# Page table, cached decays, first key pages and first rows of attention handled in the gated MLP

### What does this kernel compute?

```python
z = h @ w_in                     # q, k, v, f, u, gv and two gates
logf = log_sigmoid(f + b_f)
u = gelu(u); gv = layernorm(gelu(gv)) * ln_g + ln_b
gm = u * (tril(w_s) @ gv + b_s)                      # gated MLP, chunks of 128
# prompt attention: softmax(q k / 8 + cum_q - cum_k, causal) v
# new tokens, over the cached pages that page_table names:
k_past, v_past, lp = cache_k[page_table], cache_v[page_table], cache_logf[page_table]
suffix = cumsum(lp, reverse=True) - lp               # decay behind each cached key
s_past = q k_past / 8 + cn + suffix                  # joined with the new keys, softmax, v
```

### What was edited?

A class `Early` holds what attention needs first. Its buffers lie in the part of `z` that held q, k and v, which now lives on until attention ends. In `gmlp`, SyncE loads the page table, then the first eight key pages, and stores the suffix sums; GpSimd orders the table, gathers the cached log forget values and loads the first pair's rows of q, k and v; VectorE does the sixteen scans after the variances and the addition after `ws_new`; TensorE does the matmul of the pages' sums after the first third of u. In `attend` these steps are gone, the turning of the new tokens' q and k comes after the first three turns of the prompt's rows, the diagonal queries are copied in slot 0, and the small constants' chain goes to slot 1, the new keys' scores to slots 3 to 5.

```diff
+class Early:
+    KS, VS, QUADS = 8, 3, 4
...
+        self.k_pg = take(KS * DA).rearrange("p (a n) -> p a n", n=DA)
+        self.v_pg = take(VS * QUADS * DA).rearrange("p (a n) -> p a n", n=DA)
+        self.qka = take(2 * PT * RA).rearrange("p (w t n) -> p w t n", w=2, n=RA)
...
 def gmlp, SyncE:
+                sp.dma_start(early.table_in_order[:], io["page_table"]...).then_inc(early.table_in, 16)
                 sp.dma_start(ws[:], io["w_s"][0].rearrange("g t s -> t g s")).then_inc(loaded, 16)
...
+                sp.wait_ge(early.table_ready, 1)
+                pages = early.page_numbers(nc, 0)
+                for n in range(early.KS):
+                    early.load_key_page(sp, n, pages[n])
+                sp.wait_ge(early.later_ready, 1)
+                for a in range(2):
+                    rows = g.decays[a * PAGES:(a + 1) * PAGES].rearrange("u h (q k) -> h u q k", q=4)
+                    for h in range(H):
+                        sp.dma_start(rows[h], early.later[:, a, h, :]).then_inc(early.decay_out, 16)
                 sp.wait_ge(normed, NT)
 gmlp, GpSimd:
+                    pool.dma_start(early.page_rows[:], ...).then_inc(early.rows_in, 16)
+                pool.wait_ge(early.table_in, 16)
+                nc.gpsimd.tensor_copy(early.table[:]..., early.table_in_order[:]...).then_inc(early.table_ready, 1)
+                pool.wait_ge(early.rows_in, 16)
+                for a in range(2):
+                    pool.indirect_dma_start(early.lf_pages[:, a]..., None, io["cache_logf"][0]...,
+                                            bass.IndirectOffsetOnAxis(early.page_rows[:, a:a + 1], 0)).then_inc(early.lf_in[a], 16)
...
+                for which, src in enumerate((g.q_rows[0:SEQ, :], io["new_k_prompt"][0, 0]...)):
+                    pool.dma_start(early.qka[:, which, :, 2:2 + 2 * HD], src...).then_inc(early.qk_in[which], 16)
+                pool.dma_start(early.va, io["new_v_prompt"][0, 0]...).then_inc(early.v_rows_in, 16)
                 pool.wait_ge(fT_copied, 4)
 gmlp, TensorE:
                 product_u(0)
+                pe.wait_ge(early.set_up, 3)
+                pe.wait_ge(early.summed, 1)
+                pe.wait_ge(f_abs, 1)
+                nc.tensor.matmul(ps[:, 6, 384:384 + 2 * H], early.same_seq, early.page_sum...,
+                                 start=True, stop=True).then_inc(early.later_done, 1)
                 product_u(1)
 gmlp, VectorE:
                 last.then_inc(have_var, 1)
+                for a in range(2):
+                    dve.wait_ge(early.lf_in[a], 16)
+                    for h in range(H):
+                        last = v.tensor_tensor_scan(early.later[:, a, h, P - 2::-1], g.ones[:, 0:P - 1],
+                                                    early.lf_pages[:, a, P - 1:0:-1, h], 0.0, ALU.mult, ALU.add)
+                    last.then_inc(early.scanned, 1)
+                dve.wait_ge(early.scanned, 2)
+                v.tensor_tensor(early.page_sum, early.later[:, :, :, 0], early.lf_pages[:, :, 0, :], ALU.add)\
+                    .then_inc(early.summed, 1)
                 dve.wait_ge(f_exp, 1)
...
                 v.tensor_tensor(ws_new[:], ws_new[:], ..., ALU.mult).then_inc(wsT_ready, 1)
+                dve.wait_ge(early.later_done, 1)
+                v.tensor_tensor(early.later, early.later, ps[:, 6, 384:384 + 2 * H]..., ALU.add).then_inc(early.later_ready, 1)
                 dve.wait_ge(f_log, 1)
 attend, TensorE:
                 for x in first_qk:
                     qk_transposes(x)
-                pe.wait_ge(diag_ready, 2 * KC)
-                pe.wait_ge(new_copied, 1)
+                new_transposes()
                 for s in range(SLOTS + 1):
...
+                    if s == 0:
+                        pe.wait_ge(diag_ready, 2 * KC)
+                        pe.wait_ge(new_copied, 1)
                     if s < SLOTS:
                         sample_scores(s)
 attend, VectorE:
                         row_max(s)
+                    if s == 0:
+                        new_columns()
...
-                    if s == 0:
-                        for a in range(2):
-                            dve.wait_ge(lf_in[a], 16)
-                            for h in range(H):
-                                last = nc.vector.tensor_tensor_scan(later[:, a, h, P - 2::-1], ...)
...
+                    if s == 1:
+                        dve.wait_ge(consts, 5)
                         link(nc.vector.tensor_scalar(row_mod[:], row[:], DEC_S - 1, None, ALU.bitwise_and))
...
-                    if s == 1:
-                        dve.wait_ge(later_done, 1)
-                        nc.vector.tensor_tensor(later, later, ps[:, 7, 256:256 + 2 * H]..., ALU.add).then_inc(later_ready, 1)
-                    if s == 2:
+                    if s == 3:
                         dve.wait_ge(c_pe, 1)
...
-                gmlp(nc, io, g, ps, *u_and_f)
-        attend(nc, io, g, ps)
+                gmlp(nc, io, g, ps, *u_and_f, early)
+            attend(nc, io, g, ps, early)
```

More of the change, by code:

```diff
@@ L394, in _, with __init__, take, page_numbers @@
                 pool.wait_ge(out, 6 * 16)
-def gmlp(nc, io, g, ps, w_u, w_f, bf, u_in, f_in):
+class Early:
+    KS, VS, QUADS = 8, 3, 4
+    RA = 2 * HD + 4
+    def __init__(self, io, m, z_mem, z):
+        flat, used = z[:].rearrange("p a b t n -> p (a b t n)"), [0]
+        def take(n):
+            used[0] += n
+            return flat[:, used[0] - n:used[0]]
+        KS, VS, QUADS, RA = self.KS, self.VS, self.QUADS, self.RA
+        self.k_pg = take(KS * DA).rearrange("p (a n) -> p a n", n=DA)
+        self.v_pg = take(VS * QUADS * DA).rearrange("p (a n) -> p a n", n=DA)
+        self.qka = take(2 * PT * RA).rearrange("p (w t n) -> p w t n", w=2, n=RA)
+        self.va = take(PT * 2 * HD).rearrange("p (t n) -> p t n", t=PT)
+        self.same_seq = take(P)
+        self.page_sum = take(2 * H).rearrange("p (a h) -> p a h", a=2)
+        assert used[0] <= 3 * NT * 512
+        self.after_gv = flat[:, 3 * NT * 512:]
+        self.lf_pages = self.v_pg[:, 2 * QUADS:3 * QUADS, :].rearrange("p a n -> p (a n)")\
+            .rearrange("p (a k h) -> p a k h", a=2, h=H)
+        self.later = self.v_pg[:, QUADS:2 * QUADS, :].rearrange("p a n -> p (a n)").rearrange("p (a h k) -> p a h k", a=2, h=H)
+        self.table_in_order, self.table = (z_mem.sb(n, [1, DEC_B * PAGES], I32) for n in ("table_in_order", "table"))
+        self.page_rows = z_mem.sb("page_rows", [P, 2], I32)
+        self.table_in, self.table_ready, self.rows_in, self.lf_in = (m.sem("table_in"), m.sem("table_ready"), m.sem("rows_in"),
+                                                                     m.sems("lf_in", 2))
+        self.set_up, self.scanned, self.summed = m.sem("set_up"), m.sem("scanned"), m.sem("summed")
+        self.later_done, self.later_ready, self.decay_out = m.sem("later_done"), m.sem("later_ready"), m.sem("decay_out")
+        self.k_in, self.qk_in, self.v_rows_in = m.sems("k_in", KS), m.sems("qk_in", 2), m.sem("v_rows_in")
+        self.k_pool = io["cache_k"][0].rearrange("n p h d -> n p (h d)")
+        self.n_pool = io["cache_k"].shape[1]
+    def page_numbers(self, nc, s):
+        return nc.values_load_multi_w_load_instructions(
+            self.table[0:1, 4 * s:4 * s + 8], engines=(mybir.EngineType.SP,), min_val=0, max_val=self.n_pool - 1,
+            skip_runtime_bounds_check_because="the table names pages of the pool")[1]
+    def load_key_page(self, sp, n, page):
+        sp.dma_start(self.k_pg[:, n % self.KS, :], self.k_pool[bass.ds(page, 1)].rearrange("a p n -> (a p) n"))\
+            .then_inc(self.k_in[n % self.KS], 16)
@@ L400, in gmlp @@
+def gmlp(nc, io, g, ps, w_u, w_f, bf, u_in, f_in, early):
     UB = 4
@@ L426, in _ @@
             def _(sp):
+                sp.dma_start(early.table_in_order[:], io["page_table"].rearrange("b n -> (b n)")
+                             .rearrange("(a n) -> a n", a=1)).then_inc(early.table_in, 16)
                 sp.dma_start(ws[:], io["w_s"][0].rearrange("g t s -> t g s")).then_inc(loaded, 16)
@@ L453, in _ @@
                 nc.gpsimd.memset(f_one[:], 1.0).then_inc(masked, 1)
+                with nc.allow_non_contiguous_dma(reason="a page's number a partition"):
+                    pool.dma_start(early.page_rows[:], io["page_table"].rearrange("b n -> (b n)")
+                                   .rearrange("(a p) -> p a", p=P)).then_inc(early.rows_in, 16)
+                pool.wait_ge(early.table_in, 16)
+                nc.gpsimd.tensor_copy(early.table[:].rearrange("a (u q j) -> a u q j", q=4, j=early.QUADS),
+                                      early.table_in_order[:].rearrange("a (u j q) -> a u q j", q=4, j=early.QUADS))\
+                    .then_inc(early.table_ready, 1)
@@ new lines, in _ @@
+                pool.wait_ge(early.rows_in, 16)
+                for a in range(2):
+                    pool.indirect_dma_start(early.lf_pages[:, a].rearrange("p k h -> p (k h)"), None,
```

(144 more changed lines are left out.)

2 lines of the change are left out of this document (removed).

### What did one profiled run look like?

One profiled execution on the slowest core, in us unless ns is written; L12 is line 12 of the kernel. 1 busy time (PEld: TensorE's weight loads), 2 busy tenths in 40 slices (PEclk: granted clock), 3 DMA queues, 4 the chain that ended last, 5 costly groups with the idle time before them and its releaser, 6 DMA issues. The chain is left out here.

```text
span 1775.0 us, 32227 instructions
## 1 busy us (share of the span) xinstructions
PE 1496.3 (84%) x11799; PEld 949.9 (54%) x11799; DVE 705.0 (40%) x1187; ACT 392.4 (22%) x692; POOL 236.5 (13%) x250
## 2 busy tenths in 40 slices
PE   5999998964798999999679899998993299998955
PEld 3444444643566766667379899993442233332312
DVE  2111011834465656656444645533344311111119
ACT  1000001301243444434133333320011011110102
POOL 0000000011201001000031413211323001110031
PEclk8999999986899999999879999998996599999977
DMA  8343332014999999999345454536110759786644
GB/s 337 128 137 129 136 121 87 15 38 131 306 348 328 375 308 362 347 324 354 113 119 142 108 141 118 135 102 227 59 61 30 244 207 313 268 279 209 227 170 181
DMA packets 248303, 344.47 MB, mean 194 GB/s; under 512 B 20284, under 2 KB 150989, under 8 KB 248150
## 3 DMA queue, kind: packets, MB, share of 16 engines
q1 hardware_dynamic: 218024, 279.11, 47.7%
q0 software_dynamic: 15360, 48.88, 7.7%
q10 hardware_dynamic: 14784, 14.68, 2.5%
HBM read 522.77 MB, written 27.44 MB: 310 GB/s over the span
## 5 line engine op out<-in xcount | busy, mean ns | idle before, releaser
L322 PE MATMUL ps<-w_w,g_arena 128*128 128x512 f32 x512 | 228.3, 605 | 7.4 <-issue 3.9
L1403 PE MATMUL ps<-mix_x_hi,mix_w_hi 128*128 128x352 f32 x576 | 188.2, 327 | 20.3 <-DVE mix_x_lo L1367 17.3
L1403 PE MATMUL ps<-mix_x_hi,mix_w_lo 128*128 128x352 f32 x576 | 186.8, 324 | 0.0
L1403 PE MATMUL ps<-mix_x_lo,mix_w_hi 128*128 128x352 f32 x576 | 186.1, 323 | 0.0
L2071 PE MATMUL ps<-we_w_gu,ex_xT 128*32 128x512 f32 x1344 | 152.8, 606 | 15.8 <-DMA we_w_gu<-w_exp_up 12.3
L322 PEld LDWEIGHTS ps<-w_w,g_arena 128*128 128x128 f32 x512 | 97.5, 193 | 127.1 <-issue 125.8
L948 PE MATMUL ps<-g_ident,att_k_pg 128*128 128x128 f32 x1024 | 139.0, 279 | 30.8 <-DVE att_kT L1126 30.4
L948 PEld LDWEIGHTS ps<-g_ident,att_k_pg 128*128 128x128 f32 x1024 | 117.5, 143 | 54.1 <-issue 50.0
L1445 DVE TENSOR_TENSOR mix_w_lo<-mix_w_raw,mix_w_hi 128x1024 fp32r<-128x1024 f32 x73 | 125.8, 1754 | 33.9 <-ACT mix_w_hi L1430 25.5
L1266 ACT COPY att_kT<-ps 128x512 f32<-128x512 f32 x128 | 74.9, 585 | 251.0 <-PE ps L948 251.0
L1577 PE MATMUL ps<-mo_w_o,m_mT 128*128 128x512 f32 x256 | 114.3, 602 | 11.0 <-DMA mo_w_o<-w_o 11.0
(11 more groups left out here) (377 smaller groups left out, 1869.2 us busy)
## 6 DMA issues: line engine op xcount, KB each, us to landing
we_w_gu<-w_exp_gate SPq DMA_DIRECT2D x168, 512.0 KB
we_w_dn<-w_exp_down SPq DMA_DIRECT2D x84, 1024.0 KB
we_w_gu<-w_exp_up ACTq DMA_DIRECT2D x160, 512.0 KB
att_k_pg<-cache_k SPq DMA_DIRECT2D x256, 256.0 KB, 6.4
att_v_pg<-cache_v SPq DMA_DIRECT2D x256, 256.0 KB, 5.5
mix_w_raw<-w_in SPq DMA_DIRECT2D x49, 512.0 KB
g_arena<-w_ada SPq DMA_DIRECT2D x16, 1024.0 KB
y_rows<-g_arena POOLq DMA_DIRECT2D x21, 512.0 KB, 6.3
```

Source lines behind the costliest of these rows:

```text
L322: last = nc.tensor.matmul(ps[:, b, :], g.hT[:, k, t * P:(t + 1) * P], w[s][:, k, :], start=(k == 0), stop=(k == KD - 1))
L1403: last = nc.tensor.matmul(out, w[p][:, at], v[:, x, :], start=(i == 0 and k == 0), stop=(i == len(w_chunks) - 1 and k == 2))
```

### What were the times without the change?

| what | us |
|---|---|
| median of 3 runs | 1773.47 (1768.09 to 1778.05) |
| profiled execution | 1776.73 |
| its span | 1775.0 |
| TensorE busy | 1496.3 (84%) |
| VectorE busy | 705.0 (40%) |
| ScalarE busy | 392.4 (22%) |
| GpSimd busy | 236.5 (13%) |

### Faster or slower?

Faster: a run takes 1.0% less time than it did.

The changed kernel takes 1756.22 us (median of 4 runs, 1752.11 to 1760.46) beside 1771.61 us for the kernel before: ratio 0.990, 95% interval 0.9874 to 0.9925, so about 17.7 us of 1771.6 are saved, and by the interval between 13 and 22 (the two medians differ by 15.4). The profiled execution took 1760.46 us, its span is 1758.7.

The account below looks back on a forecast made before the run. TensorE's order of work was taken to set the time in gated MLP and attention. Attention's terms gave 26 us (15, 8 and 5, less 2); less about 7.7 and 1 to 2 for the clock, net about 17: 1757 us, range 1748 to 1767.

Parts of the forecast that it names:

- The opening: Start of attention: first key page turned about 7 us after the stage opens instead of 22.2, minus 15 us.
- The first slots: Attention's slots 0 and 1: scans leave, minus 8; decays' wait and tail go, minus 5; query columns' wait, plus 2 us.
- scans 8: Slot 1 of attention: the sixteen scans leave it, minus 8 us.
- decays 5: First slots of attention: the wait for the first unit's decays and its tail go, minus 5 us.
- 2 for slot 0: Slot 0 of attention gains a wait for the query columns, plus 2 us.
- the constants' chain takes the addition's place at no gain: End of slot 1: the 2.28 us addition leaves, but the constants' chain takes its place, zero gain.
- The price in the gated MLP: VectorE's full chain there takes scans, addition and a sum, about 7.7 us paid in full; lower TensorE clock, 1 to 2 more.
- The way to the other side: Gather of cached decays lands some 15 us after VectorE reaches it, stalling the gated MLP: about 1782 us.

### Why was the prediction right?

The main cause of the measured gain is the opening of attention: the first key page is turned 6.87 us behind it instead of 22.20, which is worth 15.3 us. The first slots give 11.4 more (71.27 to 59.88 us), and the gated MLP takes 9.2 back (84.38 to 93.58). The sum is 17.5 us. The timed runs show a ratio of 0.990, about 17.7 us; that the two meet this closely is luck, since the interval reaches from 13 to 22 us and the profiled executions differ by 16.3 as a whole.

These lines, the first seven from the kernel before and the last two from the changed one, go with what follows:

```profile
361.14 19.10 PE L499 MATMUL ps<-g_arena,u_w_u 128*128 128x352 f32 x64
...
398.39 1.07 PE L899 MATMUL ps<-g_ident,att_qka 128*66 128x128 f32 x4
...
408.13 0.43 POOL L851 TENSOR_SCALAR_AFFINE_SELECT att_own_seq<-att_own_seq 32x256 f32<-32x256 f32 x1
...
410.26 0.69 DVE L1096 TENSOR_SCALAR att_qkT<-ps 66x512 f32<-66x512 f32 x1
...
438.91 1.07 PE L948 MATMUL ps<-g_ident,att_k_pg 128*128 128x128 f32 x8 [2.58 <-DVE att_kT L1126]
...
450.13 1.06 PE L948 MATMUL ps<-g_ident,att_k_pg 128*128 128x128 f32 x8 [1.96 <-DVE att_kT L1126]
...
461.40 1.94 PE L948 MATMUL ps<-g_ident,att_k_pg 128*128 128x128 f32 x8 [4.87 <-DVE att_kT L1126]
```

```profile
405.94 0.43 POOL L901 TENSOR_SCALAR_AFFINE_SELECT att_own_seq<-att_own_seq 32x256 f32<-32x256 f32 x1
...
445.23 1.89 PE L999 MATMUL ps<-g_ident,z_z 128*128 128x128 f32 x8 [2.68 <-DVE att_kT L1174]
```

- **The opening, forecast as 15 us: right in size, with too much credit for the loads.** The prediction saw that VectorE's copies of the query columns stood behind GpSimd's constants and gathers, but put the gain down to pages, rows and decays that lie ready, and had no term for the order alone. With attention's order alone changed and every load left where it was, the first page was turned after 11.74 us: 10.5 of the 15.3 come with the order, and that kernel already took 0.9959 of the time before (0.9937 to 0.998). Before, VectorE's copies stood first in its program and waited for GpSimd's last constant until 408.60; the turn of the first rows had ended at 399.5, and its reading stood behind them until 410.26. The Trainium skill says of it on the page "PSUM — Partial Sum Buffer", section "Engine vs sequencer instructions", that the queues of ScalarE, VectorE and GpSimd are strict FIFO; this trace agrees, with 9.48 us of idle VectorE while that finished turn was waiting to be read. The early loads give the rest: with the pages and rows loaded by attention again the opening is 11.30 us, 4.4 more than with the change. The split holds for the order changed first. The early work shortens the same wait, since it takes loads and gathers out of GpSimd's program: the last constant ends 5.1 us behind the opening in the changed kernel (406.37 - 401.29) and 16.9 before (408.56 - 391.63). What the early work would give with the old order was not run.
- **The first slots, forecast as 11 us (scans 8, decays 5, less 2 for slot 0): the sum is right, 11.4, but partly by luck.** The wait behind the scans fell by 7.2 us (7.90 to 0.66). The waits around the first decays fell by 4.2 (1.96 and 4.87 to 2.68). The new wait for the query columns is 2.9. That makes 8.5. The other 2.9 had no term: TensorE is busy 1.9 us less with this work (its busy time is modelled), at a higher granted clock, 1.00 instead of 0.73 in the second of these slots (419.64 to 427.01 us, before 429.38 to 438.91), and smaller waits give 1.0. That the constants' chain takes the addition's place at no gain is right: TensorE waits 2.60 us there, before 2.58. With the scans, the addition and the stores put back into attention the first slots take 74.04 us, with three waits of 5.59, 4.62 and 4.10 us, instead of 59.88.
- **The price in the gated MLP, forecast as 7.7 us plus 1 to 2 for the clock: right, 9.2.** VectorE, which was busy 9.6 to 9.9 of each 10 us there before, reaches its tiles later by the work put ahead of them, 5.08 + 0.18 + 2.27 = 7.53 us. TensorE loses 2.1 us of that in the first two thirds of u, where it now stands 1.67 us behind ScalarE, which had itself waited for VectorE, and 5.2 in its wait before the third tile, 7.87 us instead of 2.69. Behind that wait the granted clock was 0.50, half of 2.4 GHz, from 360 to 370 us; from the third tile to the last third of u it took 5.14 us (365.20 to 370.34) instead of 3.86 (357.28 to 361.14). "Perfetto Trace Analysis", section "Matmul Optimizations", in the Trainium skill says that the matmul engine scales its power by its utilization and wants its matmuls back to back; the trace agrees, with the clock at 1.00 ahead of the wait and 0.50 behind it. The last 0.5 us lie at the end of the stage.
- **The price hangs on the place, not on the work.** With the same scans and addition in the stretch in which VectorE waits for the last third of u, the gated MLP took 85.05 us and the kernel 1749.31, ratio 0.9861 (0.982 to 0.9903). That also clears the early loads and the buffer that lives on: both were there.
- **The way to the other side did not come, and its sum was wrong.** The prediction feared a gather of the cached decays that lands 15 us late, for a time of 1782 us; its own terms give 1757 + 15 = 1772. The gather was issued at 314.3 and 315.7 us and landed in about 5; VectorE reached its scans at 326.22 without a wait.

Open is why part of the gain is gone further on. In the two profiled executions 13.4 of the 17.5 us are left when the next stage opens (895.92 - 307.25 = 588.67 us behind the start of the gated MLP before, 575.30 after). Two units take 1.0 and 1.9 us longer, the first with a wait of 0.7 us for a key page that the kernel before did not have there, and the end of attention takes 1.2 longer. There TensorE's last wait for value pages was 4.54 us instead of 4.04, and the eight matmuls behind it took 1.94 us instead of 1.06. The other traces speak for differences between executions and not for the change: with all of the early work kept and the sums in the idle stretch, the same two units took 23.76 and 28.12 us, where they took 23.75 and 27.86 before and 24.76 and 29.74 with the change, and the end of attention took 42.01 us, against 42.03 and 43.23. What sets it in one execution was not followed up.

### What carries over to other kernels?

When a stage opens late, first find the instruction that stands at the head of an engine's queue and what it waits for; moving it behind work that is ready shortened the opening by 10.5 us here, without a single load moved. Look for a stretch where the engine is idle and nobody waits for it before you hoist work over a stage's boundary: with the same 7.5 us of VectorE work the gated MLP took 9.2 us longer in one place and 0.7 in another. Sum such a move by stages: from one trace to the next the opening agreed within 0.01 us and the first slots within 1.6 where the work was nearly the same, while the time of the whole kernel varied by 8. And sum it by its waits as well, since a sum that comes out right can hide a term that was missing.

### What did the runs show of the hardware?

A copy that stood first in VectorE's program, and waited, kept a finished turn of TensorE's unread for 10.8 us (399.46 to 410.26); with the order alone changed the opening fell from 22.20 to 11.74 us, though the loads had looked like its cause.

TensorE's granted clock fell to half during a wait of 7.87 us in the middle of the gated MLP, and 24 matmuls of 128x128 behind it took 5.30 us; in the kernel before, whose wait there was 2.69 us, eight took 1.13 and the clock stayed at 1.00. But the length of a wait alone does not tell what follows. With the sums put back into attention the wait was 2.70 us, and the clock still fell: 16 such matmuls took 3.50 us. Ahead of attention's last value pages, eight matmuls behind a wait of 4.04 us took 1.06 us in the kernel before, and behind one of 3.40 us they took 1.93 with attention's order alone changed.
